# One row broadcast moved from SyncE's queue to ScalarE's: the head rows `cb` of a forgetting-attention layer on eight cores

## The chip, the cores and the metric

The kernel runs on all eight NeuronCores of one Trainium2 chip, one program on each core and no traffic between them. The metric is the device time of the slowest core in microseconds. Core c computes the output of the tokens 128c to 128c+127.

## The reference

One decoder layer over 1024 tokens of width 1024, in float32, cut to what matters here:

```python
hn = rms_norm(h, norm_pre)
q, k, v, z_attn, f_logit, u_pool, z_pool = split(hn @ w_in)
log_f = log_sigmoid(f_logit + b_f)
# forgetting_attention, 16 heads of 64, causal:
c = cumsum(log_f, axis=1)
s = q @ k.T * scale + c[t] - c[s]          # masked where s > t
attn = softmax(s) @ v * silu(z_attn)
pool = multi_scale_pool(u_pool, w_pool, pool_scale) * silu(z_pool)
mix = concat([attn, pool]) @ w_out
h = h + rms_norm(mix, norm_post)
out = h + sigmoid(h @ w_pg) * (p @ w_pe)
```

The term c[t] drops out of the softmax. The term -c[s] depends on the head and the key alone, so the kernel keeps it as one row of 1024 numbers for each head.

## The kernel before

Every core projects all 1024 tokens to k and v, and its own 128 tokens to everything else. Each matmul is made of three (L661 to L663): the high part of each operand by the high part of the other, and the two mixed products. So every weight piece (128 rows by 512 columns, 256 KB) is loaded by SyncE into `w_raw` (L604), ScalarE copies it to its high part `w_h` (L851, function `copy`), and VectorE (L1123) or GpSimd (L1034) subtracts to give the low part `w_l`. Sixteen places hold pieces; a load waits until the last matmul of the piece before it in its place has ended.

One text, `ORDER`, gives a sequence of events, and each engine walks it and acts on the events that concern it. So within an engine the order is fixed by that text, and between engines only semaphores order the work. `load` events are put into it by `with_loads`, right behind the piece that frees the place. Eight of the places lie where `x_raw` was and open when the last projection that reads it (`LAST_X`) is done.

For head n the chain is:

- `scores,n`: TensorE, five matmuls into `sc` (L821 to L824). It waits for the shift of head n-1.
- `shift,n`: VectorE, L1210, `e_sb` from `sc` and `cb`, with the row minimum. It waits for `cb_in` to reach 16(n+1), which is the landing of this head's row in `cb`.
- `exp,n`: ScalarE, L992, in place on `e_sb`. It waits for the shift.
- `norm,n`: VectorE, L1216 and L1218.
- `turn,n`: TensorE, eight transposes of `e_sb` into `tp` (L672). `turned,n`: ScalarE (L851, `pT`) and VectorE (L1223).
- `values,n`: TensorE, eight matmuls (L844). `collect,n`: ScalarE (`pv_tmp`) and VectorE.

The row of the head lies in DRAM (`c8_scratch`, 16 rows of 1024). A load of it reads one row of 4 KB for each of the 128 partitions, 512 KB in all, into the single buffer `cb`. The row of head 0 is loaded at the event `cb` (L642). The row of head n+1 may be loaded as soon as the shift of head n has read `cb`; SyncE does it at the event `turn,n`, behind a wait for `s_shifted` (L644 and L645), with its weight loads ahead and behind it in one queue:

```python
elif e[0] == "turn" and e[1] + 1 < HEADS:
    sp.wait_ge(s_shifted, e[1] + 1)
    sp.dma_start(cb[:], c8_dram[e[1] + 1:e[1] + 2, :].broadcast_to([P, S])).then_inc(cb_in, 16)
```

After head 13's values come the pieces `oa` of the output projection, then the norm, the gate (`g`) and the store.

Of the kernel before, what the change touches and what calls it, by code (L numbers as in the profile page):

```python
# [22 lines left out]
P = 128  # L23
D = 1024
S = 1024
# [4 lines left out]
HEADS = 16  # L30
# [224 lines left out]
def bank(unit):  # L255
    return BANK[unit]
# [44 lines left out]
def build_program(nc):  # L301
# [16 lines left out]
    c8_dram = nc.dram_tensor("c8_scratch", [HEADS, S], F32, kind="Internal").ap()  # L318

    with ExitStack() as ctx:  # L320
# [44 lines left out]
        cb = sb("cb", [P, S])  # L365
# [104 lines left out]
        cb_in = sem("cb_in")  # L470
# [35 lines left out]
        s_shifted = sem("s_shifted")  # L506
# [88 lines left out]
        @block.sync  # L595
        def _(sp):
            def load(m):

                if BEFORE[m] == "x":
                    done(sp, LAST_X)  # L600
                elif BEFORE[m] is not None:
                    slot_used(sp, BEFORE[m])
                kind, _, n = SLOT_KEYS[m]
                sp.dma_start(slot_at(w_raw, m), w_vf[n] if kind == "vf" else w[W_ROW[m]]).then_inc(w_in[PLACE[m]], 16)  # L604

            def load_x(j, k):

                if j == 0 and k < 2:
                    sp.dma_start(x_raw[:, k, half(j)], xq[j, k]).then_inc(x_first if k == 0 else x_in[0][0], 16)
                else:  # L610
                    sp.dma_start(x_raw[:, k:k + 2, half(j)], xq[j, k:k + 2].rearrange("k p t -> p k t"))\
                      .then_inc(x_in[j][k // 2], 16)

            for e in SCRIPT:
                if e[0] == "load" or e[0] == "first":
                    load(e[1])
                elif e[0] == "dx":
                    load_x(e[1], e[2])
                elif e[0] == "dconsts":
                    sp.dma_start(cst[:], consts_in).then_inc(consts_loaded, 16)  # L620
                elif e[0] == "dmasks":
                    sp.dma_start(masks[:], masks_in).then_inc(masks_loaded, 16)
                elif e[0] == "dloc":
                    sp.dma_start(xn[:], x_loc).then_inc(loc_in, 16)
                elif e[0] == "dhalo":
                    sp.dma_start(halo_x[:], x_halo).then_inc(halo_in, 16)
                elif e[0] == "dtok":
                    b = e[1]
                    if b >= 4:
                        sp.wait_ge(x_squared, b - 3)  # L630
                    sp.dma_start(xt[b % 4][:], x_tok[b]).then_inc(xt_in[b % 4], 16)
                elif e == ("spread", 1):
                    sp.wait_ge(spread_done, 2)
                    sp.dma_start(valid_sb[:], valid.broadcast_to([HEADS, S])).then_inc(f_in, 16)
                elif e[0] == "c8":

                    sp.wait_ge(c8_ready, 1)
                    sp.dma_start(c8_dram, c8[:]).then_inc(c8_stored, 16)
                elif e[0] == "cb":
                    sp.wait_ge(c8_stored, 16)  # L640
                    sp.wait_ge(pooled_f, GROUPS)
                    sp.dma_start(cb[:], c8_dram[0:1, :].broadcast_to([P, S])).then_inc(cb_in, 16)  # L642
                elif e[0] == "turn" and e[1] + 1 < HEADS:
                    sp.wait_ge(s_shifted, e[1] + 1)  # L644
                    sp.dma_start(cb[:], c8_dram[e[1] + 1:e[1] + 2, :].broadcast_to([P, S])).then_inc(cb_in, 16)  # L645
                elif e == ("done", LAST_X):
                    done(sp, LAST_X)
                    sp.dma_start(p_raw[:], p_own).then_inc(p_in, 16)
                    sp.dma_start(gpost_b[:], g_post.broadcast_to([P, D])).then_inc(late_in, 16)
                    sp.dma_start(x_own[:], x_res).then_inc(late_in, 16)  # L650
                elif e[0] == "done" and e[1][0] == "g":
                    h = e[1][1]
                    sp.wait_ge(out_ready, h + 1)
                    sp.dma_start(out[:, half(h)], gt[:, half(h)]).then_inc(out_stored, 16)
            sp.wait_ge(out_stored, 32)
# [193 lines left out]
        def _(act):  # L849
# [74 lines left out]
            for e in SCRIPT:  # L924
# [27 lines left out]
                elif e[0] == "spread":  # L952
                    j = e[1]
                    if j == 1:
                        act.wait_ge(halo_spread, 1)
                        act.wait_ge(consts, 4)
                        copy(rinv_loc[:, 0:PAD], pv[:, 0, 0:PAD])
                    act.wait_ge(spread_done, j + 1)
                    if j == 1:
                        copy(rinv_loc[:, PAD:LOC], tp[:, OWN]).then_inc(loc_rinv, 1)  # L960
                    copy(rinv_b[:, half(j)], tp[:, 4 * j:4 * j + 4].rearrange("p b t -> p (b t)")).then_inc(rinvb_done, 1)
                elif e[0] == "loc":

                    act.wait_ge(loc_in, 16)
                    act.wait_ge(consts_loaded, 16)
                    for k in range(KB):
                        last = copy(xn[:, k], xn[:, k], gpre[:, k:k + 1])
                    last.then_inc(loc_scaled, 1)
                elif e[0] == "f_act":

                    act.wait_ge(f_ready, TB)
                    act.activation(f_exp[:], f_tok[:], ACT.Abs).then_inc(f_act, 1)
                    act.wait_ge(f_act, 1)
                    act.activation(f_exp[:], f_exp[:], ACT.Exp, scale=-1.0).then_inc(f_act, 1)
                    act.wait_ge(f_act, 2)
                    act.activation(f_exp[:], f_exp[:], ACT.Ln, bias=1.0).then_inc(f_act, 1)
                elif e[0] == "pool_hi":
                    g = e[1]
                    act.wait_ge(pooled_f, g + 1)
                    if g >= 2:  # L980
                        done(act, ("u", g - 2, 0))
                    copy(pooled_h[g % 2][:], pooled_raw[g % 2][:]).then_inc(pooled_hi, 1)
                elif e[0] == "done":
                    unit_out(e[1])
                elif e[0] == "p_split":
                    act.wait_ge(p_in, 16)
                    copy(p_h[:], p_raw[:]).then_inc(p_hi, 1)
                elif e[0] == "exp":
                    n = e[1]
                    s = slice(n % 2, n % 2 + 1)  # L990
                    act.wait_ge(s_shifted, n + 1)
                    act.activation(e_sb[:], e_sb[:], ACT.Exp, bias=neg_max[:, s], scale=-1.0, accum_out=den[:, s])\  # L992
                       .then_inc(e_done, 1)
                elif e[0] == "turned":
                    n = e[1]
                    for q in range(2):
                        act.wait_ge(t_ready, 2 * n + q + 1)
                        if n:
                            act.wait_ge(pv_ready, n)
                        copy(pT[:, 4 * q:4 * q + 4, 0], tp[:, 4 * q:4 * q + 4]).then_inc(t_hi, 1)  # L1000
                elif e[0] == "collect":

                    n = e[1]
                    hd = n % 2
                    act.wait_ge(pv_ready, n + 1)
                    if n:
                        act.wait_ge(pv_added, n)
                    copy(pv_tmp[DH * hd:DH * hd + DH], pv[DH * (1 - hd):DH * (1 - hd) + DH, n % 2]).then_inc(pv_copied, 1)
                    if n == HEADS - 1:
                        act.activation(warm[:, 0:1], eps_sb[:], ACT.Sqrt)  # L1010
                elif e[0] == "gated":
                    g = GATED.index((e[1], e[2]))
                    act.wait_ge(at_gated, g + 1)
                    copy(at_h[:, e[1]:e[2]], at_f[:, e[1]:e[2]]).then_inc(at_hi, 1)
                elif e[0] == "mix":
                    for h in range(2):
                        act.wait_ge(mix_ready, h + 1)
                        act.activation(gt[:, half(h)], bank_at(bank(("op", h, 0))), ACT.Square, accum_out=mix_ssq[:, h:h + 1])\
                           .then_inc(mix_sq, 1)
                    act.wait_ge(mix_sum, 1)  # L1020
                    act.activation(mix_ssq[:, 2:3], mix_ssq[:, 2:3], ACT.Sqrt, bias=eps_sb[:], scale=1.0 / D)\
                       .then_inc(mix_rms, 1)
                    act.activation(warm[:, 1:2], eps_sb[:], ACT.Tanh)
# [322 lines left out]
```

## Time and profile before

| | us |
|---|---|
| median of 3 runs | 371.11 |
| the three runs | 371.11, 370.7, 403.92 |
| the profiled execution | 372.54 |
| its slowest core's span (core 7) | 370.4 |
| spans of the other seven cores | 362.4 to 366.1 |

The profile's page is of core 7. The time of an execution holds about 2.1 us beyond the span of its slowest core (372.54 against 370.4). Engines: PE is TensorE, DVE is VectorE, ACT is ScalarE, POOL is GpSimd, SP is SyncE; SPq is SyncE's own sequencer, which issues the loads. A digit string shows 40 equal slices of the span, 9.26 us each; PEclk is the clock granted to TensorE in tenths of the full one.

### The profile page before, as it was taken

The numbers are of one execution on the slowest core, as the hardware profiler recorded it, in microseconds if no ns is written. First come the engines' busy times: TensorE is split into PE (matmuls) and PEld (weight loads), VectorE is DVE, ScalarE is ACT, GpSimd is POOL, SyncE is SP. The second block draws the span as 40 slices with busy tenths as digits, with TensorE's granted clock in tenths as the row PEclk, the third lists the DMA queues.
The fourth block names the chain that finished last, engine by engine and source line by source line (L and its number), as shares of the span: only waits on it lengthen the run. The fifth ranks groups of instructions, "written<-read, shape, count | busy, mean of one in ns | idle before, by whom it ended". The sixth has DMA issues, their size and how long they took to land.

```text
span 370.4 us, 5355 instructions; the slowest of 8 cores (362.4 to 370.4 us)
## 1 busy us (share of the span) xinstructions
PE 339.1 (92%) x1990; PEld 294.7 (80%) x1990; DVE 245.2 (66%) x411; ACT 220.2 (59%) x408; POOL 70.5 (19%) x54
## 2 busy tenths in 40 slices
PE   4799899789899999999999999999999996599595
PEld 4698788679799888889999887888999884378373
DVE  1747598979546668667666585655656675777682
ACT  3779975458556576745654563653454554775771
POOL 0100034012100143411102161430030111431030
PEclk9699999999989999999999999999999998679879
DMA  7999442766727558545126364232324479979311
GB/s 192 330 314 326 137 142 76 186 173 149 163 58 211 174 188 235 168 163 143 57 58 173 82 202 142 91 110 57 113 87 140 142 179 251 330 178 318 96 58 57
DMA packets 28809, 59.71 MB, mean 161 GB/s; under 512 B 3264, under 2 KB 3520, under 8 KB 28784
## 3 DMA queue, kind: packets, MB, share of 16 engines
q1 hardware_dynamic: 28784, 59.37, 55.5%
q8 instruction: 16, 0.26, 0.3%
q14 instruction: 9, 0.07, 0.1%
HBM read 58.77 MB, written 0.59 MB: 160 GB/s over the span
## 4 chain that ended last, share of the span: by engine, by line
PE 70%; DMA 11%; DVE 7%; ACT 5%; SPq 4%; issue 2%; ACTq 0%; DVEq 0%
PE pj L661 18%; PE pj L663 17%; PE pj L662 17%; DMA w_raw<-w 7%; DMA xt<-x_tok 4%; PE pv L844 4%; PE tp L672 4%; SPq L604 2%; PE sc L822 2%; PE sc L821 2%; PE sc L661 1%; DVE w_l L1123 1%; ACT xt L942 1%; PE sc L663 1%; PE sc L662 1%
## 5 line engine op out<-in xcount | busy, mean ns | idle before, releaser
L1034 POOL TENSOR_TENSOR w_l<-w_raw,w_h 128x512 fp32r<-128x512 f32 (+1 forms) x50 | 70.3, 1412 | 290.1 <-ACT w_h L851 290.0
L851 ACT ACTIVATE w_h<-w_raw 128x512 fp32r<-128x512 f32 (+1 forms) x152 | 89.5, 625 | 50.8 <-DMA w_raw<-w 44.6
L1123 DVE TENSOR_TENSOR w_l<-w_raw,w_h 128x512 fp32r<-128x512 f32 (+1 forms) x102 | 72.8, 739 | 32.6 <-ACT w_h L851 32.0
L661 PE MATMUL pj<-w_h,x_h 128*128 128x256 f32 (+2 forms) x272 | 85.1, 313 | 7.0 <-DVE w_l L1123 6.2
L663 PE MATMUL pj<-w_h,x_l 128*128 128x256 f32 (+2 forms) x272 | 82.6, 304 | 0.0
L662 PE MATMUL pj<-w_l,x_h 128*128 128x256 f32 (+2 forms) x272 | 82.5, 303 | 0.0
L661 PEld LDWEIGHTS pj<-w_h,x_h 128*128 128x128 f32 x272 | 53.0, 195 | 9.7 <-DVE w_l L1123 6.4
L663 PEld LDWEIGHTS pj<-w_h,x_l 128*128 128x128 f32 x272 | 52.8, 194 | 1.7
L662 PEld LDWEIGHTS pj<-w_l,x_h 128*128 128x128 f32 x272 | 52.9, 195 | 1.5
L661 PE MATMUL pj<-x_h,w_h 128*128 128x512 f32 x120 | 48.0, 400 | 0.0
L662 PE MATMUL pj<-x_l,w_h 128*128 128x512 f32 x120 | 47.2, 394 | 0.0
L663 PE MATMUL pj<-x_h,w_l 128*128 128x512 f32 x120 | 47.1, 393 | 0.0
L851 ACT ACTIVATE k_st<-kf 64x512 fp32r<-64x512 f32 x32 | 20.2, 630 | 30.4 <-DVE kf L1074 17.3
L1078 DVE TENSOR_TENSOR k_st<-kf,k_st 64x512 fp32r<-64x512 f32 x32 | 22.6, 707 | 12.3 <-ACT k_st L851 12.1
L663 PEld LDWEIGHTS pj<-x_h,w_l 128*128 128x128 f32 x120 | 22.7, 189 | 5.2
L1223 DVE TENSOR_TENSOR pT<-tp,pT 128x512 fp32r<-128x512 f32 x32 | 20.5, 683 | 9.2 <-ACT pT L851 9.1
L662 PEld LDWEIGHTS pj<-x_l,w_h 128*128 128x128 f32 x120 | 22.8, 190 | 4.4
L661 PEld LDWEIGHTS pj<-x_h,w_h 128*128 128x128 f32 x120 | 22.8, 190 | 4.4
L1210 DVE CUSTOM_DVE_ANT_0 e_sb<-sc,cb 128x1024 f32<-128x1024 f32 x16 | 19.5, 1221 | 7.0 <-PE sc L824 4.5
L992 ACT ACTIVATE e_sb<-e_sb,neg_max 128x1024 f32<-128x1024 f32 x16 | 18.4, 1148 | 9.6 <-DVE neg_max L1210 9.5
L851 ACT ACTIVATE pT<-tp 128x512 fp32r<-128x512 f32 x32 | 17.3, 595 | 11.1 <-PE tp L672 8.5
L844 PE MATMUL pv<-pT,v_s 128*128 128x256 f32 x128 | 19.0, 293 | 4.0 <-DVE pT L1223 4.0
(216 smaller groups left out, 552.7 us busy)
## 6 DMA issues: line engine op xcount, KB each, us to landing
w_raw<-w SPq DMA_DIRECT2D x148, 256.0 KB, 3.5
cb<-c_scratch SPq DMA_DIRECT2D x16, 512.0 KB, 5.0
xt<-x_tok SPq DMA_DIRECT2D x8, 512.0 KB, 10.9
x_raw<-xq SPq DMA_DIRECT2D x7, 512.0 KB, 11.3
w_raw<-w_vf SPq DMA_DIRECT2D x4, 272.0 KB, 5.7
xn<-x_loc SPq DMA_DIRECT2D x1, 576.0 KB, 10.2
x_raw<-xq SPq DMA_DIRECT2D x2, 256.0 KB, 6.1
gpost_b<-g_post SPq DMA_DIRECT2D x1, 512.0 KB, 8.7
```

What stands on the lines that cost most here:

```text
L661: pe.matmul(dst, a_h, b_h, start=start, stop=False)
L662: pe.matmul(dst, a_h, b_l, start=False, stop=False)
L663: return pe.matmul(dst, a_l, b_h, start=False, stop=stop)
L672: last = pe.transpose(dst[:, n, :], b, ident[:])
L844: last = pe.matmul(pv[:, n % 2], v_s[quarter % 2][:, b, n % QH].rearrange("p s d -> p (s d)"), pT[:, b].rearrange("p s t -> p (s t)"), sta ...
L851: return act.activation(dst, src, ACT.Copy, scale=scale)
L992: act.activation(e_sb[:], e_sb[:], ACT.Exp, bias=neg_max[:, s], scale=-1.0, accum_out=den[:, s])\
L1034: pool.tensor_tensor(slot_at(w_l, m), slot_at(w_raw, m), f32(slot_at(w_h, m)), ALU.subtract)\
L1078: last = dve.tensor_tensor(k_st[i % 2][other, hd, half(j)], kf[rows, n % 2], f32(k_st[i % 2][rows, hd, half(j)]), ALU.subtract)
L1123: dve.tensor_tensor(slot_at(w_l, m), slot_at(w_raw, m), f32(slot_at(w_h, m)), ALU.subtract)\
L1210: dve.tensor_tensor_reduce(e_sb[:], sc[:], cb[:], -SCALE, 3e38, ALU.add, ALU.min, neg_max[:, s])\
L1223: dve.tensor_tensor(pT[:, 4 * q:4 * q + 4, 1], tp[:, 4 * q:4 * q + 4], f32(pT[:, 4 * q:4 * q + 4, 0]), ALU.subtract).then_inc(t_lo, 1)
```

## The change

The load of the row of head n+1 is taken from SyncE's event `turn,n` and put on ScalarE at the event `exp,n`, between its wait for the shift of head n and the exp. The row of head 0 stays on SyncE. The wait for `s_shifted` on SyncE goes with the load. Nothing else is changed.

```diff
@@ -640,9 +640,6 @@
                     sp.wait_ge(c8_stored, 16)
                     sp.wait_ge(pooled_f, GROUPS)
                     sp.dma_start(cb[:], c8_dram[0:1, :].broadcast_to([P, S])).then_inc(cb_in, 16)
-                elif e[0] == "turn" and e[1] + 1 < HEADS:
-                    sp.wait_ge(s_shifted, e[1] + 1)
-                    sp.dma_start(cb[:], c8_dram[e[1] + 1:e[1] + 2, :].broadcast_to([P, S])).then_inc(cb_in, 16)
                 elif e == ("done", LAST_X):
                     done(sp, LAST_X)
                     sp.dma_start(p_raw[:], p_own).then_inc(p_in, 16)
@@ -989,6 +986,8 @@
                     n = e[1]
                     s = slice(n % 2, n % 2 + 1)
                     act.wait_ge(s_shifted, n + 1)
+                    if n + 1 < HEADS:
+                        act.dma_start(cb[:], c8_dram[n + 1:n + 2, :].broadcast_to([P, S])).then_inc(cb_in, 16)
                     act.activation(e_sb[:], e_sb[:], ACT.Exp, bias=neg_max[:, s], scale=-1.0, accum_out=den[:, s])\
                        .then_inc(e_done, 1)
```

SyncE's queue before, from the weight loads that lie ahead of the row of head 14 to the end of the program. The first `cb` row is that of head 14, the second that of head 15:

```order
L604 DMA w_raw<-w 128x512 x9
L645 DMA cb<-c_scratch 128x1024
L604 DMA w_raw<-w 128x512 x12
L648 DMA p_raw<-p_own 128x256
L649 DMA gpost_b<-g_post 128x1024
L650 DMA x_own<-x_own 128x1024
L604 DMA w_raw<-w 128x512 x8
L645 DMA cb<-c_scratch 128x1024
L604 DMA w_raw<-w 128x512 x17
```

The same queue in the changed kernel, from the row of head 0 on:

```order
L642 DMA cb<-c_scratch 128x1024
L604 DMA w_raw<-w 128x512 x92
L645 DMA p_raw<-p_own 128x256
L646 DMA gpost_b<-g_post 128x1024
L647 DMA x_own<-x_own 128x1024
L604 DMA w_raw<-w 128x512 x25
```

The fourteen rows that stood among the 92 weight loads, and the one among the last 25, are gone from this queue; the weight loads keep their order.

ScalarE before, around the exp of head 13 (L992). The numbers behind `w_h` tell the two groups of places apart (70 the first eight, 73 the later eight); `pT` is head 12's, `pv_tmp` too:

```order
L851 ACTIVATE pT<-tp 128x4x128 x2
L851 ACTIVATE w_h_70<-w_raw 128x512 x3
L992 ACTIVATE e_sb,den<-e_sb,neg_max 128x1024
L851 ACTIVATE w_h_70<-w_raw 128x512 x2
L851 ACTIVATE pv_tmp<-pv 64x256
```

ScalarE in the changed kernel, the same place, where the load of head 14's row now stands (all lines below L645 have moved up by three, those behind L990 by one):

```order
L848 ACTIVATE pT<-tp 128x4x128 x2
L848 ACTIVATE w_h_70<-w_raw 128x512 x3
L990 DMA cb<-c_scratch 128x1024
L991 ACTIVATE e_sb,den<-e_sb,neg_max 128x1024
L848 ACTIVATE w_h_70<-w_raw 128x512 x2
L848 ACTIVATE pv_tmp<-pv 64x256
```

And ScalarE in the changed kernel around the exp of head 14, with head 13's `pT` and `pv_tmp`:

```order
L848 ACTIVATE w_h_73<-w_raw 128x512 x3
L848 ACTIVATE pT<-tp 128x4x128 x2
L848 ACTIVATE w_h_70<-w_raw 128x512
L990 DMA cb<-c_scratch 128x1024
L991 ACTIVATE e_sb,den<-e_sb,neg_max 128x1024
L848 ACTIVATE w_h_73<-w_raw 128x512
L848 ACTIVATE w_h_70<-w_raw 128x512
L848 ACTIVATE pv_tmp<-pv 64x256
```

Each load stands directly ahead of its exp; the order of all other instructions of ScalarE is as before.

## Rows read from the trace of the kernel before

**Rows 1.** The page: busy time by engine, PE and its clock by slices
```profile
PE 339.1 (92%) x1990; PEld 294.7 (80%) x1990; DVE 245.2 (66%) x411; ACT 220.2 (59%) x408; POOL 70.5 (19%) x54
...
PE   4799899789899999999999999999999996599595
...
PEclk9699999999989999999999999999999998679879
```

**Rows 2.** Stretches: length, PE, PEld, DVE, ACT, POOL busy; PEclk, DMA share, GB/s
```profile
100.00:200.00 100.00, 100.00 (x644) 90.05 (x645) 65.62 (x111) 61.55 (x114) 19.15 (x14) 0.98 0.49 145
200.00:300.00 100.00, 100.00 (x593) 87.11 (x592) 63.04 (x108) 51.13 (x94) 25.40 (x18) 1.00 0.40 119
...
300.00:304.00 4.00, 4.00 (x23) 3.40 (x22) 3.18 (x6) 1.26 (x2) 0.00 (x0) 1.00 0.81 230
304.00:308.00 4.00, 2.65 (x12) 1.84 (x11) 3.09 (x5) 3.35 (x6) 0.00 (x0) 1.00 0.94 171
...
320.00:324.00 4.00, 3.33 (x11) 2.54 (x11) 2.28 (x6) 3.41 (x7) 1.28 (x1) 0.50 0.89 343
```

**Rows 3.** Timeline of PE: start, length, what, idle before and its releaser
```profile
311.62 0.47 PE L821 MATMUL sc<-k_st,q_st 128*128 128x512 f32 x1 [1.83 <-issue]
320.20 2.05 PE L844 MATMUL pv<-pT,v_s 128*128 128x256 f32 x8 [3.63 <-DVE pT L1223]
324.55 0.79 PE L661 MATMUL pj<-w_h,at_h 128*128 128x512 f32 x1 [1.02 <-DVE w_l L1123]
```

**Rows 4.** Timeline of SyncE's issues around the rows of heads 14 and 15
```profile
299.66 0.43 SPq L645 DMA_DIRECT2D cb<-c_scratch  x1
...
305.70 5.27 SPq L604 DMA_DIRECT2D w_raw<-w  x10
...
328.10 1.37 SPq L645 DMA_DIRECT2D cb<-c_scratch  x1
```

**Rows 5.** DMA issues in short windows (from 299.6, 177.3, 327.9, 310.5), last figure us to landing
```profile
cb<-c_scratch SPq DMA_DIRECT2D x1, 512.0 KB, 7.2
...
cb<-c_scratch SPq DMA_DIRECT2D x1, 512.0 KB, 3.8
...
cb<-c_scratch SPq DMA_DIRECT2D x1, 512.0 KB, 6.1
...
w_raw<-w SPq DMA_DIRECT2D x1, 256.0 KB, 10.0
```

**Rows 6.** Timeline of ScalarE and VectorE from head 13's exp to head 14's norm
```profile
295.50 1.14 ACT L992 ACTIVATE e_sb<-e_sb,neg_max 128x1024 f32<-128x1024 f32 x1
299.21 0.63 ACT L851 ACTIVATE w_h<-w_raw 128x512 fp32r<-128x512 f32 x1 [1.04 <-DMA w_raw<-w]
...
314.00 1.15 ACT L851 ACTIVATE w_h<-w_raw 128x512 fp32r<-128x512 f32 x2 [3.25 <-DMA w_raw<-w]
316.42 1.67 ACT L851 ACTIVATE w_h<-w_raw 128x512 fp32r<-128x512 f32 x3 [1.27 <-DMA w_raw<-w]
...
320.54 0.63 ACT L851 ACTIVATE w_h<-w_raw 128x512 fp32r<-128x512 f32 x1 [1.35 <-DMA w_raw<-w]
321.08 1.13 ACT L992 ACTIVATE e_sb<-e_sb,neg_max 128x1024 f32<-128x1024 f32 x1
...
322.34 0.16 DVE L1216 RECIPROCAL rden<-den 128x1 f32<-128x1 f32 x1 [1.69 <-ACT e_sb L992]
```

**Rows 7.** Line L645 of the whole span: ns min/median/max, first and last start
```profile
L645 SPq DMA_DIRECT2D cb<-c_scratch x15: 327/429/1370, 112.2 to 328.1; - x15
```

**Rows 8.** Timeline around head 10's norm (DVE) and turn (PE)
```profile
257.86 0.75 DVE L1218 TENSOR_SCALAR e_sb<-e_sb,rden 128x1024 f32<-128x1024 f32 x1
...
259.25 1.04 PE L672 MATMUL tp<-masks,e_sb 128*128 128x128 f32 x8
```

**Rows 9.** Head 15's shift on core 7, and who waited for it on core 5
```profile
334.36 1.22 DVE L1210 CUSTOM_DVE_ANT_0 e_sb<-sc,cb 128x1024 f32<-128x1024 f32 x1 [2.12 <-issue]
...
332.00 0.47 PE L661 MATMUL sc<-w_h,p_h 128*128 128x512 f32 x1 [0.90 <-DVE neg_max L1210]
```

## The prediction

> **What bounds the kernel now.** I read the page's head first, then busy time by stretches, then TensorE's idle gaps in its timeline, and last what stands behind each gap. From 100 to 300 us TensorE is busy all the time: 100.00 of 100.00 us in both stretches, while ScalarE is busy 61.55 and 51.13 us [rows 2]. Thirteen of the fifteen moved loads (heads 1 to 13) fall in there, so in that stretch the change can only cost time; it cannot win any. The waits are in the last fifth. At 311.62 TensorE has idled 1.83 us, at 320.20 another 3.63 us for head 13's `pT`, and at 324.55 another 1.02 us for a `w_l` [rows 3]. The same stretch has the low clock: 0.50 from 320 to 324, which is 1.2 GHz all through, against 1.00 (2.4 GHz) from 200 to 308 [rows 2]. The page's slices show both at once: both TensorE's digit and PEclk's leave 9 in the 34th slice, which starts at 306 us [rows 1].
>
> Behind the 3.63 us stands data, not arithmetic. ScalarE idles 3.25 us until a weight piece lands at 314.00, 1.27 us until the next at 316.42, and 1.35 us until one at 320.54 [rows 6]. The pieces are late because ten of them are issued back to back from 305.70 on, a load just behind them takes 10.0 us to land [rows 5], and the DMA engines run at a share of 0.94 and 171 GB/s from 304 on, 0.89 and 343 GB/s from 320 on [rows 2]. Right ahead of that burst SyncE issued the row of head 14, at 299.66 [rows 4]; it landed 7.2 us later, at 306.9, where a row alone in the queues takes 3.8 us [rows 5]. So 512 KB that no one needs before head 14's shift (about 315) share the start of the burst on which TensorE's longest wait hangs.
>
> **The change, part by part.**
>
> *Head 14's row leaves the burst.* ScalarE reaches exp 13 at 295.50 [rows 6], so the row is issued 4.2 us earlier than 299.66 and, at 3.8 to 7.2 us, lands between 299.3 and 302.7 instead of at 306.9. The DMA engines have room there: the share is 0.81 from 300 to 304 [rows 2]. What the burst is spared is the row's own transfer, 0.524 MB. At 343 GB/s that is 1.5 us, at 230 GB/s 2.3 us, at 171 GB/s 3.1 us [rows 2]. I take 2.0, between the first two, as the burst as a whole runs between those rates. TensorE's gap holds it (3.63 us). What could take it back: the piece that ScalarE awaits at 299.21 (1.04 us of idle) [rows 6] now shares the queues with the row and may be up to 1.5 us late; VectorE's work up to the scores of head 14 hangs on it. But those scores start at 311.62, and the gap of 3.63 us lies behind them [rows 3], so that delay is swallowed unless it exceeds about 1.6 us (3.63 less the 2.0 gained). Term: **-2.0 us**, bounds -3.1 and 0.
>
> *ScalarE issues the row of head 15 ahead of exp 14.* No row shows a DMA issued by ScalarE. SyncE's fifteen of the same load took 327 to 1370 ns, median 429 [rows 7]. Exp 14 is on the path: it starts right behind a `w_h` of 0.63 us that began at 320.54, VectorE idles 1.69 us for it before head 14's norm [rows 6], and a `w_l` behind the norm ends TensorE's 1.02 us at 324.55 [rows 3]. If ScalarE's sequencer makes the issue while the `w_h` runs, the cost is nothing; if it comes in line, it is 0.43; at most 1.37. I take the median whole: **+0.4 us**.
>
> *The other thirteen rows (heads 1 to 13).* Each puts 0.43 us into ScalarE ahead of an exp, about 5.6 us in all, against some 87 us of idle in the two stretches of 100 us [rows 2]. What matters is the shortest slack on TensorE's side. The closest head is 10: its norm ends at 258.61 (257.86 + 0.75) and TensorE starts the turn at 259.25, 0.64 us later [rows 8]. 0.43 fits into that. Taken as **0**; at 1.37 us it would cost 0.7 there.
>
> *SyncE loses fifteen issues and waits.* Its weight loads wait for places that TensorE frees, so what is saved (0.43 us each) lets a load go earlier only where it stood directly behind a row. The last row is the one that counts: 1.37 us of issue at 328.10 [rows 4]. It delays nothing that TensorE waits for on core 7. **0**.
>
> *Head 15's shift.* VectorE idles 2.12 us before it, though scores and buffers are ready [rows 9]: it is the landing of the row, 6.1 us behind 328.10 [rows 4, 5]. Issued at 321 this goes. On core 7 TensorE did not wait for it; on core 5 it did, 0.90 us [rows 9]. For the slowest core as profiled: **0**, down to -0.9 for another.
>
> Sum: -2.0 + 0.4 = -1.6 us. Against the profiled execution's own 372.54 us that makes 370.9. The median of the runs is 371.11, 1.4 us lower than the profiled one, so as a median I forecast 371.1 - 1.6 = **369.5 us**.
>
> **The rivals.**
>
> *The burst stays as long as it is (371.5).* If the queues stay saturated whatever is taken out ahead, because other cores fill the memory's bandwidth, or the row merely delays the pieces issued between 296 and 300, the first term is 0 and +0.4 is left. For it: 171 GB/s at a share of 0.94 [rows 2], which is a queue held up by something else than its own bytes. Against it: the row's 7.2 us instead of 3.8 says that it queues with the pieces. The Trainium skill's page "DMA: Bandwidth & Descriptors", section "Issuing engines are not separate DMA queues", says that transfers run on the same 16 DMA engines whoever starts them and that a second issuer saves only sequencer time; the trace cannot yet say. By that rule moving the load in time could help, but moving it to another engine could not.
>
> *The clock comes back earlier (366).* The wait of 3.63 us is followed by 4 us at 0.50 [rows 2, 3]. If TensorE idles 2 us less there, the clock may not fall, or for less. Work that took 4 to 8 us at 1.2 GHz takes 2 to 4 us less at 2.4 GHz. 369.5 less 3.5 is 366. For it: the dip stands only where TensorE waits. Against it: the 1.83 us ahead of it and the 1.02 behind it stay.
>
> *ScalarE's issue is dear: slower (373.6).* If an issue takes the 1.37 us of the longest row on ScalarE and the burst gives nothing, exp 14 costs 1.4 and head 10's turn 0.7 (1.37 - 0.64), and up to 0.4 more is lost at the other heads (an allowance): +2.5. It decides from where the issue exceeds the 0.64 us of head 10 [rows 8] and the burst yields less than about 1 us. For it: ScalarE is busy 59% [rows 1] and is in order, so that everything behind exp waits too, the `w_h` copies above all. Against it: the median issue took 0.43 [rows 7]. The Trainium skill's page "Perfetto Trace Analysis", section "DMA Instruction — HWDGE (DVE, Sync)", says that the block that writes descriptors is shared and that a sequencer waits for the lock while the other uses it. By it a ScalarE issue would wait up to one more issue of SyncE.
>
> **How the numbers follow.** Forecast (burst shortened, 368 to 370.8): 0.45. Burst unchanged (371 to 372): 0.25. Clock (364.5 to 368): 0.17. Dear issue (372 to 375): 0.13. The range holds all but the ends of the last two: 365.5 to 373.6. Two per cent, 7.4 us, is about what a measurement of this kernel can tell from no change. Faster than 363.7 would need the clock's whole gain on top of the forecast, 0.04; slower than 378.5 would need an issue of several us in line, 0.03; within, 0.93.
>
> **What the changed profile would show.** The row of head 14 is issued near 295 and lands before 303. The pieces of the burst land 1.5 to 2.3 us earlier, and TensorE's wait for `pT` of head 13 falls from 3.6 to about 1.6. A DMA row on ScalarE takes 0.33 to 0.45 us, and exp starts that much later behind a shift that it used to follow at once. The idle time before head 15's shift is gone. From 100 to 300 TensorE stays at 100%. The prediction is wrong if the pieces land at the same times as before, if a gap of over 0.3 us opens between 100 and 300, or if an issue on ScalarE takes over 0.7 us.

## The result and the profile after

The changed kernel takes 376.84 us (median of 5 runs, 376.11 to 401.81) against 371.11 (5 runs, 370.31 to 403.92). The ratio is 1.0176, with a 95% interval of 1.0139 to 1.0213: slower by 1.8%, where 1.6 us less was forecast (369.5 us, with a range of 365.5 to 373.6). Ratios here and below leave out executions in which one half of the chip ran at a lower clock and longer than the other, or that took over 1.5% more than the fastest; the medians and ranges don't, and e1 to e4 have no ratio, as the record gives none there. The page's head, its busy times, slices and two queues:

```profile
span 374.6 us, 5355 instructions; the slowest of 8 cores (368.7 to 374.6 us)
...
PE 340.5 (91%) x1990; PEld 294.5 (79%) x1990; DVE 242.4 (65%) x411; ACT 220.7 (59%) x408; POOL 69.3 (19%) x54
...
PE   4799899789999998999999999999999966589595
...
PEclk9699999999999999999999999999999988669879
...
q1 hardware_dynamic: 26624, 51.51, 49.0%
q10 hardware_dynamic: 2160, 7.87, 8.9%
```

The page is of core 2; before it was core 7, which was an outlier: it alone had a span above 366.1 us. So core by core the change costs more than the slowest spans tell (374.6 against 370.4), and core 7 itself got shorter (368.8), for it had stood 2.8 us behind the mean of the cores already at 147 us. The busy times are within 3 us of those of [rows 1]. Queue q10 is ScalarE's: 15 rows, 7.87 MB, which filled the 16 DMA engines for 8.9% of the span. The same stretches as in [rows 2], on core 7:

```profile
100.00:200.00 100.00, 99.39 (x640) 88.28 (x640) 63.31 (x111) 60.83 (x112) 18.63 (x15) 1.00 0.58 150
200.00:300.00 100.00, 99.87 (x595) 86.95 (x593) 60.64 (x104) 49.23 (x92) 23.70 (x17) 1.00 0.47 119
300.00:304.00 4.00, 1.90 (x8) 1.62 (x9) 2.58 (x4) 1.89 (x3) 0.00 (x0) 1.00 0.35 130
304.00:308.00 4.00, 1.51 (x6) 0.96 (x5) 3.06 (x5) 2.89 (x6) 0.00 (x0) 0.94 0.85 200
320.00:324.00 4.00, 4.00 (x12) 2.65 (x12) 3.87 (x9) 2.22 (x5) 0.09 (x1) 0.50 0.99 255
```

TensorE is no longer busy all through: 99.39 us from 100 to 200, and from 300 to 304 only 1.90 of 4.00 us where it was 4.00. Its timeline on core 7 shows the gaps, beside those of [rows 3]:

```profile
147.13 0.50 PE L658 MATMUL pj<-w_h,x_h 128*128 128x512 f32 x1 [0.61 <-DVE w_l L1122]
...
302.10 0.47 PE L658 MATMUL pj<-w_h,poolT_h 128*128 128x512 f32 x1 [2.24 <-DVE kf L1073]
...
307.60 0.79 PE L658 MATMUL pj<-w_h,poolT_h 128*128 128x512 f32 x1 [2.48 <-DVE w_l L1122]
...
312.20 0.47 PE L818 MATMUL sc<-k_st,q_st 128*128 128x512 f32 x1 [0.73 <-issue]
...
318.92 2.05 PE L841 MATMUL pv<-pT,v_s 128*128 128x256 f32 x8 [3.34 <-DVE pT L1222]
```

Two of these places had no wait before: 147.13, the first matmul of (q, 1, 0), and 302.10, the first matmul of (op, 1, 0). (These are projections, by their names in the kernel's order. The wait at 307.60 is at the third piece of (op, 1, 0), called (op, 1, 2) here.) The wait at (op, 1, 0) is 2.0 to 3.3 us on all eight cores. That at (op, 1, 2) was there before too, on this core with 1.35 us:

```profile
307.02 0.50 PE L661 MATMUL pj<-w_h,poolT_h 128*128 128x512 f32 x1 [1.35 <-DVE w_l L1123]
```

The gap for `pT` of head 13 is 3.34 us where it was 3.63 and where about 1.6 was foretold.

ScalarE's issues over the whole span of core 7, to be set beside [rows 7], and head 15's shift there, beside [rows 9]:

```profile
L990 ACTq DMA_DIRECT2D cb<-c_scratch x15: 326/327/341, 101.1 to 318.1; - x15
```

```profile
333.18 1.23 DVE L1209 CUSTOM_DVE_ANT_0 e_sb<-sc,cb 128x1024 f32<-128x1024 f32 x1
```

An issue takes 0.33 us, and the shift no longer has idle time ahead of it. Around exp 14 ScalarE on core 7 now has:

```profile
318.10 0.63 ACT L848 ACTIVATE w_h<-w_raw 128x512 fp32r<-128x512 f32 x1 [0.62 <-DMA w_raw<-w]
318.11 0.33 ACTq L990 DMA_DIRECT2D cb<-c_scratch  x1
318.64 1.14 ACT L991 ACTIVATE e_sb<-e_sb,neg_max 128x1024 f32<-128x1024 f32 x1
```

The issue lies beside the running copy. The exp starts 0.54 us behind the start of that copy, exactly as before (321.08 behind 320.54 [rows 6]), so here the issue cost ScalarE nothing.

Where the time went, as the mean over the cores of the stretch between two starts in TensorE's timeline:

```
stretch, up to the start of      before   after   difference
turn 6                           192.4    193.3   +0.8   (row 3's collision at q,1,0: 1.0 of wait)
(op, 1, 0)                       107.6    110.3   +2.7   (the new wait: 2.6)
(op, 1, 2)                         4.5      5.5   +1.0
scores 14                          4.7      4.6   -0.1
values 13                          8.2      8.1    0.0   (here the gain was to be)
(oa, 0, 1), second piece of oa     3.4      3.4    0.0
turn 15                           14.2     15.3   +1.2
first piece of g                  13.0     13.0    0.0
end of the span                   17.4     17.7   +0.3
whole span                       365.2    371.2   +6.0
```

**What the new wait is made of.** Core 5 reaches the place at nearly the same time in both kernels, so its rows can be laid side by side. Before, in its timeline (SyncE, ScalarE, VectorE, TensorE):

```profile
294.06 0.33 SPq L604 DMA_DIRECT2D w_raw<-w  x1
...
296.71 0.63 ACT L851 ACTIVATE w_h<-w_raw 128x512 fp32r<-128x512 f32 x1 [0.69 <-DMA w_raw<-w]
...
297.58 0.68 DVE L1123 TENSOR_TENSOR w_l<-w_raw,w_h 128x512 fp32r<-128x512 f32 x1
298.23 0.69 DVE L1074 TENSOR_TENSOR kf<-pj,rinv_b 128x512 f32<-128x512 f32 x1
...
300.29 0.39 PE L661 MATMUL pj<-w_h,poolT_h 128*128 128x512 f32 x1
```

After, with the row that ScalarE now issues:

```profile
293.10 0.33 ACTq L990 DMA_DIRECT2D cb<-c_scratch  x1
...
294.21 0.33 SPq L604 DMA_DIRECT2D w_raw<-w  x1
...
301.28 0.63 ACT L848 ACTIVATE w_h<-w_raw 128x512 fp32r<-128x512 f32 x1 [3.90 <-DMA w_raw<-w]
...
301.94 0.69 DVE L1122 TENSOR_TENSOR w_l<-w_raw,w_h 128x512 fp32r<-128x512 f32 x1 [2.92 <-ACT w_h L848]
302.55 0.68 DVE L1073 TENSOR_TENSOR kf<-pj,rinv_b 128x512 f32<-128x512 f32 x1
...
303.38 0.77 PE L658 MATMUL pj<-w_h,poolT_h 128*128 128x512 f32 x1 [2.77 <-DVE kf L1073]
```

The load at 294 is the piece (op, 1, 3), number 111 in the kernel's list of pieces. Before, it was issued at 294.06 and landed 2.6 us later; now it is issued at 294.21 and lands 7.0 us later. No matmul needs it before 305; but ScalarE and VectorE work in order, and VectorE's `w_l` of this piece stands ahead of `kf`, which empties the bank that (op, 1, 0) writes. Before, `kf` ended at 298.92 and TensorE came at 300.29: 1.4 us of slack. Now the copy starts 4.57 us later, and TensorE 3.09 us later. `LAST_X` is behind that, so the loads that it opens go out later too: the first load behind the burst, `p_raw`, is issued at 312.66 instead of 308.56 on this core. The burst is not relieved; it is moved with everything else.

The loads of 10 us on core 5 from the moment at which ScalarE issues the row (queue, packets, MB, share of the 16 engines' time; then line, engine, count, KB, us to landing):

```profile
q1 hardware_dynamic: 844, 1.52, 54.2%
q10 hardware_dynamic: 144, 0.52, 42.2%
...
w_raw<-w SPq DMA_DIRECT2D x4, 256.0 KB, 7.0
cb<-c_scratch ACTq DMA_DIRECT2D x1, 512.0 KB, 7.2
```

The row is a quarter of the bytes, and its packets fill 42.2% of the 16 engines' 10 us, which is 4.2 us. (This is the time from start to end of each packet, summed over the engines.)

### The profile page after: what moved, and what is told of

Read it like the earlier page. It is cut to its first block, busy times and chain, and to the rows that moved or that the text cites. A ratio compares the mean times of both kernels' runs of the same rounds, so it can differ in the third digit from the quotient of the medians.

```text
span 374.6 us, 5355 instructions; the slowest of 8 cores (368.7 to 374.6 us)
## 1 busy us (share of the span) xinstructions
PE 340.5 (91%) x1990; PEld 294.5 (79%) x1990; DVE 242.4 (65%) x411; ACT 220.7 (59%) x408; POOL 69.3 (19%) x54
## 3 DMA queue, kind: packets, MB, share of 16 engines
q10 hardware_dynamic: 2160, 7.87, 8.9%
## 4 chain that ended last, share of the span: by engine, by line
PE 64%; DMA 16%; DVE 9%; ACT 5%; SPq 3%; issue 2%; ACTq 0%; DVEq 0%
PE pj L658 17%; PE pj L659 16%; PE pj L660 16%; DMA w_raw<-w 13%; PE pv L841 3%; PE tp L669 3%; DMA xt<-x_tok 3%; DVE w_l L1122 2%; SPq L604 2%; PE sc L819 2%; PE sc L818 2%; PE sc L658 1%; PE sc L660 1%; PE sc L659 1%; DVE k_st L1077 1%
## 5 line engine op out<-in xcount | busy, mean ns | idle before, releaser
L1033 POOL TENSOR_TENSOR w_l<-w_raw,w_h 128x512 fp32r<-128x512 f32 (+1 forms) x50 | 69.1, 1389 | 295.8 <-ACT w_h L848 295.7
L1122 DVE TENSOR_TENSOR w_l<-w_raw,w_h 128x512 fp32r<-128x512 f32 (+1 forms) x102 | 71.8, 727 | 41.1 <-ACT w_h L848 40.6
L658 PEld LDWEIGHTS pj<-w_h,x_h 128*128 128x128 f32 x272 | 52.2, 192 | 9.7 <-DVE w_l L1122 7.6
L658 PE MATMUL pj<-x_h,w_h 128*128 128x512 f32 x120 | 48.8, 407 | 0.0
```

What stands on the lines that cost most here:

```text
L658: pe.matmul(dst, a_h, b_h, start=start, stop=False)
L1033: pool.tensor_tensor(slot_at(w_l, m), slot_at(w_raw, m), f32(slot_at(w_h, m)), ALU.subtract)\
L1122: dve.tensor_tensor(slot_at(w_l, m), slot_at(w_raw, m), f32(slot_at(w_h, m)), ALU.subtract)\
```

## The experiments

Each is the kernel before with one edit, or the changed kernel. The cuts show what matters of the diff against the kernel before: lines that declare a buffer or a semaphore are left out, and in e5 to e7, e9 and e12 so is `and e[1] != 13` in SyncE's line, as in e1, by which SyncE no longer loads row 14 at the turn; in e10 it is SyncE's loads at the turn as a whole. "The wait" is TensorE's at the first matmul of (op, 1, 0); "piece 111" is (op, 1, 3). The texts written ahead of the runs say "first piece of oa" for the start of (oa, 0, 1). Figures of several cores are ranges or means over the eight cores of the profiled execution. The kernel before was run beside them on every chip, and took 375.91 us (374.8 to 379.8, 11 runs) beside e1 to e4, 376.8 (35 runs) beside e5 to e8, 375.46 (17 runs) beside e9 to e11 and 372.84 (17 runs) beside e12.

**Which row, and is it the issue? (e1 to e4)** The first asks whether row 14 alone does it:

```diff
-                elif e[0] == "turn" and e[1] + 1 < HEADS:
+                elif e[0] == "turn" and e[1] + 1 < HEADS and e[1] != 13:
...
+                    if n == 13:
+                        act.dma_start(cb[:], c8_dram[n + 1:n + 2, :].broadcast_to([P, S])).then_inc(cb_in, 16)
```

> Kernel before, but the row of head 14 alone is issued by ScalarE at the exp of head 13 (all other rows by SyncE at the turn). Theory A (the row of head 14, 4 to 8 us earlier, runs beside the weight pieces that VectorE and TensorE need before the last projection that reads x, and so delays the burst behind it): most of the 5.7 us come with this row alone, +3 to +5 us against before, with a new gap of TensorE of 2 to 3 us at the first op piece of the second half, near 300 us. Theory B (ScalarE's time for the issues): one issue, so +0.0 to 0.4 us. Theory D (the rows of heads 1 to 13, which make the gap near 146 us): no more than +1.

379.23 us (377.82 to 381.82), 3.3 above before. The wait is there on all cores, 1.3 to 3.0 us, and none at (q, 1, 0). One row of fifteen makes the greater part of the loss. The reverse, only row 14 by SyncE at the turn and all others by ScalarE:

```diff
-                elif e[0] == "turn" and e[1] + 1 < HEADS:
+                elif e[0] == "turn" and e[1] == 13:
...
+                    if n + 1 < HEADS and n != 13:
+                        act.dma_start(cb[:], c8_dram[n + 1:n + 2, :].broadcast_to([P, S])).then_inc(cb_in, 16)
```

> The changed kernel, but the row of head 14 is issued by SyncE at the turn of head 13, as before. Theory A: the gap of TensorE near 300 us is gone and the time is +0.5 to +2 us against before (the gap of 0.6 to 1.7 us near 146 us stays). Theory B: fourteen issues of fifteen remain, so the loss stays at +5 us. Theory D: the loss stays at +4 us or more.

376.01 us (375.12 to 377.81), 0.1 above before; no wait at (op, 1, 0) on any core, while that at (q, 1, 0) stays on seven of eight (0.4 to 1.1 us). I had expected 0.5 to 2 us of loss. The parts, 3.3 and 0.1, add up to 3.4 us on this chip, not to the 5.7 of the first measurement. All rows early, but by SyncE:

```diff
-                elif e[0] == "turn" and e[1] + 1 < HEADS:
+                elif e[0] == "exp" and e[1] + 1 < HEADS:
```

> All fifteen rows are issued by SyncE, at the event of the exp instead of that of the turn; ScalarE issues nothing. It parts the time of the transfer from the queue it is in. Theory A as far as the time goes (bytes that run beside the pieces slow them, whichever queue they are in): +2 to +5 us. Theory C (it is the second queue that hurts: in one queue a row waits its turn behind pieces issued before it and is done with its 512 KB in one go, in two queues they interleave and both get slow): within 1 us of before. Theory B: within 1 us of before.

375.62 us (374.65 to 377.7), 0.3 below before, where theory A had 2 to 5 us above. The wait is 0 to 1.2 us, 0.25 in the mean. Read alone this speaks for theory C, that a second queue is the trouble. But in SyncE's order the row stands behind piece 111 (0.4 us later) and ahead of piece 112, and on core 7 it was pieces 112 to 114 that took 6.4 to 7.1 us to land, while 111 took 2.7. So place and queue were not yet told apart. Last, the issue without the bytes: the kernel before with fifteen extra loads of 512 bytes by ScalarE at the exps.

```diff
+                    if n + 1 < HEADS:
+                        if n:
+                            act.wait_ge(spare_in, 16 * n)
+                        act.dma_start(warm[:, 3:4], c8_dram[n + 1:n + 2, 0:1].broadcast_to([P, 1])).then_inc(spare_in, 16)
```

> Kernel before, with fifteen more loads on ScalarE at the exps, each of 128 single numbers (512 B in all, the same count of rows to write), so ScalarE's issue is there without the bytes. Theory B: +4 us or more, as in the changed kernel. Theories A, C and D: +0 to +0.5 us, with issues of 0.33 us each and TensorE busy throughout from 110 to 295 us.

377.11 us (374.67 to 378.76), with no wait at either place. The median is 1.2 above before, inside the spread of the runs. Neither new gap comes from ScalarE's issuing.

**Place or queue? (e5, e6, e10)** The same row at ScalarE's moment, but in SyncE's queue:

```diff
+                if e == ("load", 111):
+                    sp.wait_ge(s_shifted, 14)
+                    sp.dma_start(cb[:], c8_dram[14:15, :].broadcast_to([P, S])).then_inc(cb_in, 16)
                 if e[0] == "load" or e[0] == "first":
                     load(e[1])
```

> Row 14 is issued by SyncE directly in front of weight piece 111 (op, 1, 3), i.e. at about the moment at which ScalarE issues it in the changed kernel (between pieces 110 and 111, about 291 to 293 us), but on SyncE's own queue; the other 14 rows stay with SyncE at the turn. Theory A (what counts is that the row's bytes are under way ahead of piece 111, whichever queue carries them): piece 111 lands 6 to 7 us after its issue instead of 2.7, TensorE waits 1.5 to 3 us at the first matmul of (op, 1, 0) on all cores, and the kernel is 2.5 to 4 us slower than before. Theory C (the harm is that a second queue's packets are interleaved with the first queue's): piece 111 lands at most about 1 us later than before, no wait at (op, 1, 0), time within 1 us of before.

Ratio 1.0075 (1.0040 to 1.0109), 379.93 us. The wait is 1.3 to 2.9 us on all cores, 2.4 in the mean, as with ScalarE (2.45 in e1). On core 7, first its timeline (row, piece 111, ScalarE's copy of it), then TensorE's waits from 298 to 312, then piece 111's landing:

```profile
294.90 0.43 SPq L617 DMA_DIRECT2D cb<-c_scratch  x1
297.53 3.40 SPq L604 DMA_DIRECT2D w_raw<-w  x4
...
305.23 0.63 ACT L854 ACTIVATE w_h<-w_raw 128x512 fp32r<-128x512 f32 x1 [5.34 <-DMA w_raw<-w]
```

```profile
PE pj L664 <- DVE kf L1077: 2.6, 1, 2.6
```

```profile
w_raw<-w SPq DMA_DIRECT2D x1, 256.0 KB, 7.7
```

So one queue does it too, and theory C falls. The counterpart keeps ScalarE's queue and moves the row behind piece 111:

```diff
                     copy(slot_at(w_h, m), slot_at(w_raw, m)).then_inc(w_hi["scalar"], 1)
+                    if m == 111:
+                        act.wait_ge(s_shifted, 14)
+                        act.dma_start(cb[:], c8_dram[14:15, :].broadcast_to([P, S])).then_inc(cb_in, 16)
```

> Row 14 alone is issued by ScalarE, but only behind its rounding copy of piece 111 (about 299.9 us, the moment of SyncE's old issue), on ScalarE's queue; the other rows stay with SyncE at the turn. Theory A: piece 111 lands after 2.7 us as before, no wait at (op, 1, 0), time within 1 us of before. Theory C: the second queue's row beside whatever SyncE's queue carries costs again, 2 us or more over before.

Ratio 0.9976 (0.9953 to 1.0000), 376.55 us. No wait on any core; piece 111, issued at 300.01 on core 7, lands after 2.8 us, and the row goes out at 302.82:

```profile
302.82 0.35 ACTq L931 DMA_DIRECT2D cb<-c_scratch  x1
```

e10 lets ScalarE issue all fifteen rows at the turn:

```diff
+                elif e[0] == "turn" and e[1] + 1 < HEADS:
+                    act.wait_ge(s_shifted, e[1] + 1)
+                    act.dma_start(cb[:], c8_dram[e[1] + 1:e[1] + 2, :].broadcast_to([P, S])).then_inc(cb_in, 16)
```

> All 15 rows are issued by ScalarE, but at the turn (where SyncE issued them) instead of at the exp. Theory A (place against the weight pieces decides, not the queue): no wait at (op, 1, 0) nor at (q, 1, 0), time within 1 us of before. Theory C (the second queue's row beside SyncE's loads costs): waits at one of the two places of over 0.5 us on most cores, time 2 us or more above before.

Ratio 1.0170 (1.0113 to 1.0228), 381.04 us. Only two of its seven executions are left for a ratio, 379.0 and 379.73 us, 1.0% above the median of the kernel before, so the size is uncertain. What I wrote for theory A was wrong, since it took the turn for one moment. ScalarE comes to that event when its own work allows, not when SyncE did. Just that makes this run the sharpest of all: the row falls on either side of piece 111 by chance. On cores 0, 2, 3, 6 and 7 it is issued 0.2 to 0.5 us ahead of the piece, and the wait is 1.5 to 2.6 us; on cores 1, 4 and 5 it is issued 0.2 to 0.9 us behind it, and the wait is 0. Core 7, with the row ahead, in its timeline and its waits:

```profile
299.94 0.33 ACTq L993 DMA_DIRECT2D cb<-c_scratch  x1
...
300.45 0.33 SPq L604 DMA_DIRECT2D w_raw<-w  x1
```

```profile
PE pj L658 <- DVE kf L1074: 1.5, 1, 1.5
```

Core 1, with the row behind:

```profile
297.53 0.33 SPq L604 DMA_DIRECT2D w_raw<-w  x1
...
297.72 0.33 ACTq L993 DMA_DIRECT2D cb<-c_scratch  x1
```

There the piece took 3.8 us, on core 7 it took 5.7. At 136 us the same happened with another piece: on core 6 row 3 was issued at 135.88, 0.26 us behind piece (z, 1, 5), at 135.62. That piece landed after 8.3 us all the same, and TensorE waited 2.6 us for its low part, so a quarter of a microsecond of lead does not always save a piece:

```profile
147.16 0.53 PE L658 MATMUL pj<-w_h,x_h 128*128 128x512 f32 x1 [2.60 <-POOL w_l L1034]
```

Waits like this one, between 105 us and turn 6, stand on seven of e10's cores (0.8 to 3.1 us, 1.7 in the mean of all eight; 1.2 in the changed kernel's profile). So e10's loss is not that of row 14 alone: its wait at (op, 1, 0) is only 1.2 us in the mean.

**Why is a row so dear? (e7, e9)** e7 is e1 with half of the row; the right half of head 14's row is left out:

```diff
+                        act.dma_start(cb[:, half(0)], c8_dram[n + 1:n + 2, half(0)].broadcast_to([P, HALF])).then_inc(cb_in, 16)
```

> Row 14 by ScalarE at exp 13 as in the changed kernel, but only its first half (128 x 2 KB instead of 128 x 4 KB; the right half of head 14's row is left out, so its shift uses the values of row 13 there); the other rows stay with SyncE at the turn. Theory A: the delay of piece 111 is that of the row's bytes, so it lands 4.5 to 5.5 us after its issue (2.7 before, 6.3 to 7 with the whole row) and the wait at (op, 1, 0) shrinks from 1.3 to 3.0 us to 0 to 1 us; time +0.5 to +1.5 us. Theory B (a stop in ScalarE's or the queue's work that doesn't depend on bytes): the wait stays at 1.3 to 3.0 us, time +3 us.

Ratio 1.0060 (1.0038 to 1.0081), 378.84 us. Piece 111 takes 5.8 to 7.4 us to land, the wait is 1.6 to 2.9 us: nearly as with the whole row. My expectation from bytes missed, and the wait is the one that theory B gave; e4 rules out that the issue alone makes it. e9 keeps 128 partitions of 4 KB but reads 128 different DRAM rows, those of the residual input:

```diff
+                    if n == 13:
+                        act.dma_start(cb[:], x_res).then_inc(cb_in, 16)
```

> In place of row 14, ScalarE issues at exp 13 a load of the same shape (128 partitions x 4 KB into cb) whose 128 packets come from 128 different DRAM rows (the residual input) and not 128 times from one row; the real row 14 is left out, so head 14 is computed with other numbers. The other rows stay with SyncE at the turn. Theory D (the row's packets are slow because all 128 read the same 4 KB of DRAM): the packets of ScalarE's queue take about what other packets take, piece 111 lands 3 to 4.5 us after its issue, the wait at (op, 1, 0) is 0 to 0.5 us, time within 1 us of before. Theory E (512 KB on a second queue take that long whatever they read, because two queues share the 16 engines): piece 111 lands 6 to 8 us after its issue, the wait is 1.3 to 3 us, time +2.5 to +4 us.

> The changed kernel itself, to stand beside the other two on one chip. All theories: 3 to 6 us above before; waits at (op, 1, 0) of 2 to 3.3 us and at (q, 1, 0) of 0.6 to 1.7 us on all cores.

(These two texts call the reading of one DRAM row theory D; in those of e1 to e4 the letter stood for the other thirteen rows.) e9: ratio 1.0005 (0.9971 to 1.0038), 375.52 us. Piece 111 lands after 4.7 to 5.8 us and the wait is 0.3 to 1.2 us, 0.6 in the mean: between what theories D and E said. The changed kernel on the same chip (e11): 1.0108 (1.0073 to 1.0143), 379.5 us, waits of 2.0 to 3.5 us on six cores, 0.1 and 0.7 on the other two, where I had expected them on all. What ScalarE's queue held of the 16 engines in the 10 us behind its issue, on core 7 of e9 (128 rows once), e7 (half a row 128 times), e1 (a whole row 128 times) and e4 (4 bytes of a row 128 times; there from 290 us):

```profile
q10 hardware_dynamic: 144, 0.52, 21.7%
```

```profile
q10 hardware_dynamic: 144, 0.26, 38.1%
```

```profile
q10 hardware_dynamic: 144, 0.52, 43.6%
```

```profile
q10 hardware_dynamic: 144, 0.00, 0.7%
```

2.2 us for 512 KB from different rows, 3.8 us for 256 KB and 4.4 us for 512 KB from one row; over the eight cores 1.5 to 2.2, 3.4 to 4.0 and 3.8 to 4.9 us. So at this place the row costs about twice what as many bytes from 128 rows do, and this is not the bytes' doing. That all 128 packets read the same place fits; but on core 2 of e11 the same load held the engines for only 12.9%, 1.3 us, and landed after 5.3 us:

```profile
q10 hardware_dynamic: 144, 0.52, 12.9%
```

And in the changed kernel itself it is cheap in many places. Row 1 on core 7, issued at 101.1 us, held them for 1.5 of 10 us:

```profile
q10 hardware_dynamic: 144, 0.52, 15.3%
```

Rows 2 and 10 there held them for 1.4 us each, no more than 128 different rows do. So one row read 128 times is not dear by itself. What makes it dear at one time and cheap at another stays open.

**Can the gain be had without the price? (e8, e12)** e8 moves only row 15 to ScalarE's exp 14:

```diff
-                elif e[0] == "turn" and e[1] + 1 < HEADS:
+                elif e[0] == "turn" and e[1] + 1 < HEADS and e[1] != 14:
...
+                    if n == 14:
+                        act.dma_start(cb[:], c8_dram[n + 1:n + 2, :].broadcast_to([P, S])).then_inc(cb_in, 16)
```

> Row 15 alone is issued by ScalarE at exp 14, about 3 to 8 us earlier than at the turn; all others stay with SyncE at the turn. Theory A: nothing changes up to scores 14; the wait for row 15 ahead of shift 15 (2.1 us on the slowest core, nothing on most) goes, worth 0 to 1.5 us; no wait at (op, 1, 0). Rival: the row's bytes beside the last weight pieces of the burst delay a piece that TensorE waits for near (oa, 0, 0), and the time is 1 to 2 us above before.

Ratio 0.9992 (0.9956 to 1.0027), 377.67 us: no difference. The row goes out at 319.44 on core 7, but the stretch from (oa, 0, 1) to turn 15 does not get shorter: 15.3 us in the mean, against 14.7 to 15.1 in the three runs beside it. e12 moves only row 14, within SyncE's queue, to right behind piece 111:

```diff
+                elif e[0] == "exp" and e[1] == 13:
+                    sp.wait_ge(s_shifted, e[1] + 1)
+                    sp.dma_start(cb[:], c8_dram[e[1] + 1:e[1] + 2, :].broadcast_to([P, S])).then_inc(cb_in, 16)
```

> Row 14 alone is moved, on SyncE's own queue, from the turn to the event of exp 13, which stands directly behind the load of piece 111 and ahead of piece 112; all other rows stay at the turn. It is meant to take the gain of the burst without the two prices found so far. Theory A (a price is paid only for the piece that has the row ahead of it): piece 111 lands 2.6 to 4.6 us after its issue, TensorE's wait at (op, 1, 0) is 0 to 0.5 us on average, the stretch from head 14's scores to head 13's values is 0.7 to 1.2 us shorter than with row 14 at the turn (8.1 to 8.5 us there), the stretch from the first piece of oa to head 15's turn stays at 14.2 to 15.1 us, as in the kernels that leave row 15 at the turn (15.2 to 15.5 where it is early). Time 0 to 1.5 us below before. Rival (the burst's gain is taken back by pieces 112 to 114, which now land 6.5 to 8 us after their issue): the stretch from (op, 1, 0) to (op, 1, 2) grows from 4.3 to 5.2 us or more and the time is within 0.5 us of before.

Ratio 0.9999 (0.9971 to 1.0027), 372.49 us. The stretch from scores 14 to values 13 is 7.5 us in the mean (8.1 to 8.5 in the kernels with row 14 at SyncE's turn or near it, on other chips), so the burst seems to yield 0.6 to 1.0 us; the stretch from (op, 1, 0) to (op, 1, 2) is 5.1 us instead of 4.2 to 4.7, and takes most of it back. Piece 111 itself does that, not pieces 112 to 114 as the rival says: on the five cores where it lands after 4.2 to 4.6 us the stretch is 5.5 us, on the three where it lands after 2.7 us it is 4.3 to 4.7. Both places tried for the row ahead of the burst pay for the gain: ahead of piece 111 more than it is worth, behind it about as much.

## Why the prediction was wrong, point by point

- **The step that failed** is the one on the piece awaited at 299.21: it "may be up to 1.5 us late", and "that delay is swallowed unless it exceeds about 1.6 us". Both halves were wrong. Piece 111 was 4.1 us later in landing (6.8 us in the mean of the cores after its issue, instead of 2.7). And the slack was looked for at the wrong place: I compared with the gap behind the scores of head 14, while the piece's `w_l` stands ahead of `kf`, whose bank TensorE needs 1.4 us after `kf`'s end, ahead of `LAST_X` and of the whole burst. The price is the 2.6 us of wait and the 1.0 us behind it, at (op, 1, 2), whose `w_l` follows `kf` on VectorE; e1 and e5 show the wait with the row ahead of the piece, e6 and e10's cores 1, 4 and 5 show it gone with the row behind.
- **Head 14's row leaves the burst, -2.0.** The right direction, but mis-sized: 0.0 in the changed kernel's profile (8.2 and 8.1 us), and 0.7 us between two groups of runs on several chips (7.5 us in the mean of the eight with row 14 early, e9 left out, against 8.3 in the five with it at the turn or near it). The forecast wait for `pT` of about 1.6 us was 3.34 on core 7. The rival "the burst stays as long as it is" came nearer for this term. I priced the row by bytes over the queue's rate, where e7 and e9 show that its bytes are not its price.
- **ScalarE's issue, +0.4.** The size of an issue was right (326 to 341 ns for all fifteen on core 7), its cost was not: at exp 14 it lay beside the running copy and delayed nothing, which the text had named as the case that costs nothing, and e4 shows no wait at (op, 1, 0) or (q, 1, 0) from the issues. The rival of a dear issue falls.
- **The other thirteen rows, 0.** Wrong by 0.8 us in the profile: row 3 goes out at 132.5 us instead of 139.5 on core 5 and so ahead of pieces 57 to 60, which took 6.4 to 6.8 us there instead of 2.8 to 3.6, and TensorE waits 0.6 to 1.7 us at (q, 1, 0), over the eight cores. I had costed the rows only as time on ScalarE and not as packets beside the weight pieces; the text did name the sign by which to know it, a gap of over 0.3 us between 100 and 300. In whole time e2 is 0.1 us above before with them and row 15 together, so how much of it reaches the end is not settled.
- **Head 15's shift, 0.** Its 2.12 us of idle did go (the shift at 333.18 on core 7), but the row, issued at 318.1, took 9.7 us to land amid the burst's last pieces, and the stretch from (oa, 0, 1) to turn 15 is 1.2 us longer. In e2, e3, e8, e10 and e11, with row 15 early, it is 15.2 to 15.5 us; in e1, e4 to e7, e9 and e12, with it at the turn, 14.2 to 15.1. Counted from values 13 on, though, the two groups overlap (18.2 to 18.7 us against 17.4 to 18.8), and e8, which changes this alone, shows no difference in the whole time. So that row 15 costs these 1.2 us is not shown.
- **SyncE, 0.** What it saves (0.43 us an issue) shows nowhere.
- **The clock.** It did not come back on core 7: from 320 to 324 it has 0.50 in both kernels, now with a wait of 3.34 us ahead of it.

Sum of what the stretches show: +0.8 + 2.7 + 1.0 + 1.2, and 0.3 in small ones, is 6.0 us in the mean span, against 5.7 in the median. Of these the experiments tie the 2.7 and the 1.0 to row 14; for the 1.2 the cause is open. On another chip the same kernel lost less (e11, 1.0108), with the wait at 0.1 and 0.7 us on two of eight cores.

The Trainium skill's page "DMA: Bandwidth & Descriptors", section "Issuing engines are not separate DMA queues", says that transfers run on the same 16 engines whoever starts them. e1 and e5 agree: piece 111 takes 6.1 to 7.3 us behind a row in ScalarE's queue and 6.4 to 7.7 us behind a row in its own. I had cited the rule for the burst and had not concluded from it that what one engine starts early, another engine's loads pay for.

## What to carry to other kernels

Before a load is moved to an earlier time, list the loads that are issued in the few microseconds behind the new place, and follow each to the first in-order engine that waits for it: the slack is that of the next thing behind it on that engine, not that of its own consumer. Do not price a broadcast from one DRAM row by its bytes alone: where it mattered it held the DMA engines for 3.8 to 4.9 us (e1), where the same bytes from 128 rows took 1.5 to 2.2 (e9), and elsewhere in the same kernel it took 1.4 to 1.5. And an engine that reaches an event "at the same place in the program" reaches it at another time.

## What the runs showed of the hardware that was not expected

A broadcast load of one 4 KB row to 128 partitions held the 16 DMA engines for 4.2 us amid other loads (42.2% of 10 us), but for 1.5 us at another place of the same kernel (15.3%). At the place of row 14, half of it held them for 3.8 us, 128 different rows of the same size for 2.2 us, and 4 bytes of one row for under 0.1 us. Piece 111, issued 1.1 to 2.8 us behind row 14, landed 6.1 to 7.8 us after its issue, whether in the row's queue (e5) or in another (e1, e11, the changed kernel), instead of 2.4 to 3.6 without it (the kernel before, e2, e4); on two cores of e11 it took only 4.3 and 5.0 us. Directly behind the row (0.2 to 0.5 us, e10) it took 5.7 to 6.8 us; a load issued only 0.2 to 0.9 us ahead of it landed after 2.4 to 5.4 us (piece 111 in e3, e10 and e12), and after 8.3 us in one case (e10, at 136 us).
